# Longer rows for both parts of x's split, and an up projection that walks its tokens backward

## The diff under test

Each of the 8 rows of `xs_hi` and of `xs_lo` gets 4 more fp32 places behind its 512 tokens, so that a row begins 2064 bytes after the one before it. In the loop of the first feed-forward's up projection (`l == 0`), both moving operands and the PSUM output are walked from the last token to the first. The three products, their order and their weights stay.

```diff
-        xs_hi = put("xs_hi", [P, KT, T], f32r)
-        xs_lo = put("xs_lo", [P, KT, T], f32r)
+        xs_hi = put("xs_hi", [P, KT, T + 4], f32r)[:, :, 0:T]
+        xs_lo = put("xs_lo", [P, KT, T + 4], f32r)[:, :, 0:T]
+        cursor[0] += (xs_at - cursor[0]) % LINE
...
-            def products(dst, slot, k, hi, lo, start, stop):
+            def products(dst, slot, k, hi, lo, start, stop, backward=False):
+                if backward:
+                    dst, hi, lo = dst[:, ::-1], hi[:, ::-1], lo[:, ::-1]
                 MM(dst, w_hi[slot][:, k, :], hi, start=start, stop=False)
                 MM(dst, w_hi[slot][:, k, :], lo, start=False, stop=False)
                 return MM(dst, w_lo[slot][:, k, :], hi, start=False, stop=stop)
...
-                     dst=None):
+                     dst=None, backward=False):
...
-                    last = products((acc[a % 2] if dst is None else dst)[:, 0:width], slot, k, hi[:, k, :], lo[:, k, :], k == 0, k == KT - 1)
+                    last = products((acc[a % 2] if dst is None else dst)[:, 0:width], slot, k, hi[:, k, :], lo[:, k, :], k == 0, k == KT - 1, backward)
...
                 with pe.Fori(1, UP_UNITS // 4) as g:
                     for j in range(4):
-                        unit(up + j, a0 + j, g=g)
+                        unit(up + j, a0 + j, g=g, backward=l == 0)
```

## The computation

```python
def conv_ffn(h, w_up, w_dw, b_dw, w_down):        # w_up: 1024 x 5632
    u = h @ w_up                                  # 512 x 5632
    u = causal_dwconv(u, w_dw, b_dw)              # 3 taps along the tokens
    gate, val = jnp.split(u, 2, axis=-1)
    return (jax.nn.silu(gate) * val) @ w_down

def first_block(x, mem, ...):
    for l in range(DEPTH):                        # DEPTH = 2
        ...
        x = x + jnp.concatenate([mix, mem_o], axis=-1) @ w_out[l]
        x = x + conv_ffn(rmsnorm(x, g_ffn[l]), w_up[l], w_dw_f[l], b_dw_f[l], w_down[l])
    return rmsnorm(x, g_final)
```

## Baseline

| | before |
|---|---|
| time, median of 2 runs | 1620.29 us |
| span of the profiled execution | 1618.5 us |
| its granted TensorE clock | 0.999 |
| TensorE matmul busy | 1585.6 us (98%), 8332 matmuls |
| weight loads busy | 1256.6 us (78%) |
| VectorE, ScalarE, GpSimd busy | 900.6, 722.2, 714.2 us |
| share of TensorE in the chain that ended last | 79% |

### One profiled run, no edit

How to read it: one execution, slowest core, us unless ns; L and a number is a source line. 1 busy time by engine, 2 the same in 40 slices (tenths; PEclk the granted TensorE clock), 3 DMA queues, 4 the chain that set the end, 5 groups by cost and what they waited for, 6 DMA issues and landing times.

```text
span 1618.5 us, 23394 instructions
## 1 busy us (share of the span) xinstructions
PE 1585.6 (98%) x8332; PEld 1256.6 (78%) x8332; DVE 900.6 (56%) x1463; ACT 722.2 (45%) x1131; POOL 714.2 (44%) x406
## 2 busy tenths in 40 slices
PE   8899999999999999999999999999999999999998
PEld 7556688888888887666788888888887777888776
DVE  7787545554541123556466676621176864687765
ACT  6433544444432224544355555533335653445542
POOL 4433244344444444544344444444444543335531
PEclk9999999999999999999999999999999999999999
DMA  7211132332333332255322333233331553224541
GB/s 255 72 53 53 53 110 87 103 104 91 91 112 109 100 106 69 86 137 140 95 92 86 96 104 100 85 127 96 123 112 48 163 148 124 98 80 114 158 144 52
DMA packets 57580, 168.87 MB, mean 104 GB/s; under 512 B 10272, under 2 KB 10400, under 8 KB 57504
## 3 DMA queue, kind: packets, MB, share of 16 engines
q1 hardware_dynamic: 55968, 163.53, 33.1%
q10 hardware_dynamic: 1536, 4.33, 0.9%
HBM read 141.08 MB, written 2.10 MB: 88 GB/s over the span
## 4 chain that ended last, share of the span: by engine, by line
PE 79%; DVE 10%; issue 4%; SPq 3%; ACT 3%; POOL 1%; DMA 0%; DVEq 0%; ACTq 0%; POOLq 0%
PE banks L1977 22%; PE banks L1979 22%; PE banks L1978 22%; PE banks L2023 2%; PE banks L2024 2%; PE banks L2025 2%; SPq L666 2%; PE banks L2254 1%; PE banks L2582 1%; SPq L642 1%; PE banks L2169 1%; DVE roped L1767 1%; DVE chain L1560 1%; DVE qk L1768 1%; ACT prob_c L843 1%
## 5 line engine op out<-in xcount | busy, mean ns | idle before, releaser
L690 POOL TENSOR_TENSOR w_lo<-raw,w_hi 128x1024 fp32r<-128x1024 f32 x252 | 610.9, 2433 | 687.5 <-ACT w_hi L776 687.2
L1977 PE MATMUL banks<-xs_hi,w_hi 128*128 128x512 f32 (+2 forms) x1488 | 589.8, 396 | 5.1 <-DVE xs_lo L1622 1.6
L1979 PE MATMUL banks<-xs_hi,w_lo 128*128 128x512 f32 (+2 forms) x1488 | 576.4, 387 | 0.0
L1978 PE MATMUL banks<-xs_lo,w_hi 128*128 128x512 f32 (+2 forms) x1488 | 575.8, 387 | 0.0
L776 ACT ACTIVATE w_hi<-raw 128x1024 fp32r<-128x1024 f32 x255 | 263.7, 1052 | 234.9 <-PE banks L1979 196.5
L1977 PEld LDWEIGHTS banks<-xs_hi,w_hi 128*128 128x128 f32 x1488 | 279.5, 188 | 79.4 <-issue 22.8
L1979 PEld LDWEIGHTS banks<-xs_hi,w_lo 128*128 128x128 f32 x1488 | 279.4, 188 | 57.7
L1978 PEld LDWEIGHTS banks<-xs_lo,w_hi 128*128 128x128 f32 x1488 | 279.9, 188 | 52.4 <-issue 0.5
L1977 PE MATMUL banks<-hid_hi,w_hi 128*128 128x512 f32 x352 | 136.9, 389 | 0.0
L1979 PE MATMUL banks<-hid_hi,w_lo 128*128 128x512 f32 x352 | 136.9, 389 | 0.0
L1978 PE MATMUL banks<-hid_lo,w_hi 128*128 128x512 f32 x352 | 136.9, 389 | 0.0
(11 more groups left out here) (276 smaller groups left out, 1966.3 us busy)
## 6 DMA issues: line engine op xcount, KB each, us to landing
raw<-wstream SPq DMA_DIRECT2D x255, 512.0 KB, 3.6
swap_c<-prob_c SPq DMA_DIRECT2D x256, 64.0 KB, 2.0
swap_f<-prob_f SPq DMA_DIRECT2D x88, 80.0 KB, 2.1
x<-xT SPq DMA_DIRECT2D x4, 512.0 KB, 9.6
out<-pt SPq DMA_DIRECT2D x8, 256.0 KB, 2.1
memx<-memT SPq DMA_DIRECT2D x4, 256.0 KB, 5.0
ws_sb<-wsT ACTq DMA_DIRECT2D x2, 512.0 KB, 4.2
rope_sb<-rope ACTq DMA_DIRECT2D x2, 512.0 KB, 6.3
```

Source lines behind the costliest of these rows:

```text
L690: nc.gpsimd.tensor_tensor(w_lo[s][:].rearrange("p k c -> p (k c)"), raw[s][:], w_hi[s][:].rearrange("p k c -> p (k c)").bitcast(f32), SUB) ...
L1977: MM(dst, w_hi[slot][:, k, :], hi, start=start, stop=False)
L1978: MM(dst, w_hi[slot][:, k, :], lo, start=False, stop=False)
L1979: return MM(dst, w_lo[slot][:, k, :], hi, start=False, stop=stop)
```

## Expected

The prediction took TensorE, streaming matmuls back to back, to bound the kernel where the change acts. Backward walk and shifted rows were summed to zero, so 1620 us, unchanged, with a range of 1605 to 1642 us.

## On the chip

Slower: a run takes 1.2% more time than it did.

| | before | after |
|---|---|---|
| time, median of 2 runs | 1620.29 us | 1639.03 us (1638.9 to 1639.15) |
| ratio, 95% interval | 1 | 1.0115 [1.0098, 1.0132] |
| span of the profiled execution | 1618.5 us | 1637.1 us |
| its granted TensorE clock | 0.999 | 0.998 |
| TensorE matmul busy | 1585.6 us | 1606.8 us |

The kernel is 18.7 us slower, by 1.15% and clear of its interval. From the page after: the span, the busy line and one weight-load row.

A forecast was written before the change was run, and what follows sets the result against it.

The forecast's parts named there:

- The backward walk streams one column per step, so the sum is zero.: First up loop: 960 matmuls keep count, columns, weights and order; if backward streams like forward, the change is zero.
- The rival price: First up loop: a column only every second step, 960 x 0.208 = 200 us more, about 1820 us; slower by over 2%: 0.17.
- The longer rows shift where seven of eight tiles begin; a weight load may stretch by 38 ns before anything shows.: All 4320 full-width matmuls on x's split: loads last 188 ns within the pitch of 226, leaving 38 ns.
- the part of it that isn't streaming: Up loop matmuls: some 18 of 226 ns; over 960 matmuls 17 us, the most the walk can give, about 1603 us.
- No wait hides it, a change in pace counts in full.: First up loop: TensorE busy for all of 225.00 us, so a changed column order counts in full or not at all.
- Nothing in these rows shows the walk or the shift at work, so the likeliest case is no change.: Whole kernel: profile shows neither effect, so 1620 us is likeliest; within 2% given chance 0.78.

## Looking back

### Why the prediction was right or wrong

**The main cause.** The pace of the full-width matmuls depends on where, modulo 256 bytes, the moving rows begin relative to the weight tiles. Before the change rows and weight tiles all begin at the same place modulo 256 and a matmul takes 226.7 ns from its start to the next one's; rows of 2064 bytes begin at another place for each tile, and the mean goes to 231.9 ns in a loop that only walks forward. With the longer rows alone the kernel took 1637.9 us, 17.6 of the 18.7 us. With high rows 256 bytes longer instead, which begin where they did modulo 256, it took 1620.1 us. With the weights alone moved, by 32 bytes modulo 256, and the rows left, it took 1650.7 us, and with everything moved by 32 bytes together 1620.1 us.

**"The backward walk streams one column per step, so the sum is zero."** This step failed in part: the walk is not free, though far from a halved rate. With the walk alone, on rows of 2048 bytes, the kernel took 1626.8 us, and the loop's 960 matmuls 224.0 us instead of 217.6: 233.3 ns each instead of 226.7. The rival price was a column only every second step and 200 us more; the walk's own cost is 6.4 us. On the longer rows the walk adds next to nothing: the loop took 222.7 us forward and 223.7 us backward.

**"The longer rows shift where seven of eight tiles begin; a weight load may stretch by 38 ns before anything shows."** This is the step that failed. It put the risk of the shift into the length of a load, which did not change (188 ns before, 189 after). The cost came up in the pace of the matmul that streams: the part of it that isn't streaming, which the prediction had put at some 18 ns and treated as something that could only be given back, grew by 5.3 ns, from 226.7 to 231.9 ns a matmul where nothing walks backward. And it applied to the readers of x's split outside the edited loop too: the second up loop, which the walk doesn't touch, lost 5.07 us, the first 6.13, and the rest of the kernel 7.4 us. The count of places was off as well: the longer high part also moves the low rows by 128 bytes modulo 256, so that fifteen of the sixteen rows begin elsewhere, not seven of eight tiles.

**"No wait hides it, a change in pace counts in full."** Right: TensorE was busy without a gap in both loops before and after, and the 21.2 us that its busy time grew stand beside 18.6 us of span.

**"Nothing in these rows shows the walk or the shift at work, so the likeliest case is no change."** The rows showed one pace, 226 ns, at one placement. A trace in which all operands stand in the same place to one another cannot show what another place costs; that was read as absence of an effect. The source held a hint that wasn't followed up: the kernel before puts the hidden layer at the same place modulo 256 as x's split (`h0 = cursor[0] + (xs_at - cursor[0]) % LINE`, with `LINE = 256`). The time stayed within 2% and inside the range given, 1605 to 1642 us, but 1620 us and "no change" were wrong, and that 1639 us lies in the range is luck: no term of the sum leads there.

**What is shown and what is not.** Shown: the place of rows and weights to one another sets the pace, shifts of the high rows by multiples of 256 bytes are free, and a backward walk costs about as much as a wrong place and not on top of it. Not settled: whether a period shorter than 256 bytes would do, which of the reads of weights and rows meet, whether the walk's cost comes from the moving rows or from the PSUM output, which were walked backward together, and whether it is the same effect. Moving the weights' low part alone, 1641.3 us, slowed most the product that uses it (235.8 ns), but the two others too (228.3 and 229.2). In the loop that was walked backward over the longer rows the means by tile and product went from 230.0 to 236.7 ns and none came back to 226.7. No run walks the weights from last to first.

### What to carry to other kernels

Where TensorE streams without a gap, the addresses of the moving rows and of the weight tiles are a tuning parameter: let them begin at the same place modulo 256 bytes, as this kernel did before the change, and give padding in multiples of 256 bytes or not at all. An offset that is merely the same for all tiles isn't enough: the weights 32 bytes off for every tile made the slowest kernel of all, 1650.7 us. Compare busy time over matmuls with columns over clock in such a stretch: here the excess was 13 ns a matmul at the best placement seen and 20 ns at the worst, and it multiplies with every matmul that reads the tensor, also those that the edit doesn't name. A change of a tensor's row length is a change to all of its readers.

### What the runs showed of the hardware

The pace keeps to whole cycles over a unit. At 2.4 GHz, the level that the granted clock of 1.00 stands for, the 226.67 ns of before are 544 cycles, 32 more than the 512 columns if one goes per cycle; the walk alone and the weights moved by 32 bytes both give 233.33 ns, 560 cycles, 48 more. The longer rows walked forward (222.67 us a loop) and the weights' low part moved alone (221.87 us) give no whole number for the mean matmul, 556.7 and 554.7 cycles, but they do for a unit of 24 matmuls: 13360 and 13312 cycles, against 13056 before. So a loop's 217.60 or 222.67 us are not noise: with the longer rows each of the 24 matmuls takes the same time in every one of the 40 units, to 1 ns.

Single matmuls go below the common pace: with the longer rows, walked forward, the one on the low row of tile 3 took 224.2 ns, that of the high row of tile 1 with the low weights 225.0. The mean over the tiles was still higher, and no run had a whole loop under 217.60 us. Such a figure doesn't belong to one place alone: with all weights moved by 32 bytes every matmul of a unit has the same place to them, and their means by tile and product still ran from 230.5 to 235.0 ns.

The effect is mutual. In the 384 matmuls where a piece of x's split is loaded and the weights stream, the longer rows of x's split made a matmul 5 ns longer, as much as where x's split streams: for its low part 394 ns instead of 389 when it is loaded, 395 instead of 390 when it streams.

In this kernel a matmul's stream is not independent of where the weights lie: moving the weights alone made the kernel 30 us slower (1650.7 against 1620.4 us) with every moving row where it was. In the Trainium skill, the page "SBUF — State Buffer" says under "SBUF: two separate sides" that TensorE waits for nobody on the engine side, and lists a second independent read port for weight loads. By that rule, moving the weights alone should change nothing; the 30 us speak against it, so the measurement decides.
